# Logits of two dilated-attention steps multiplied together into the halves of a bank

**Profile.** The page is one execution under the profiler, slowest core; times in us unless marked ns, Lnnn a source line. Parts: engine busy times, 40 slices in busy tenths (PEclk is TensorE's granted clock), DMA queues, the critical chain, the costliest instruction groups (busy, mean ns, idle before and its releaser), DMA issues.

```text
span 1899.4 us, 24463 instructions
## 1 busy us (share of the span) xinstructions
PE 1887.4 (99%) x9088; PEld 1560.0 (82%) x9088; DVE 1136.0 (60%) x1470; ACT 622.3 (33%) x846; POOL 140.9 (7%) x141
## 2 busy tenths in 40 slices
PE   9999999999999999999999999999999999999998
PEld 6888888888888888888888888888888888888887
DVE  7787777776666434675642354366766786325533
ACT  6313243343333233334322222323333353212221
POOL 0011002300000011002000000100110120000000
PEclk9999999999999999999999999999999999999999
DMA  4222222332233333222332443322222223332332
GB/s 166 67 78 90 78 67 78 100 100 93 95 99 99 96 114 124 79 85 84 111 95 95 116 119 99 98 89 73 79 72 73 62 69 121 100 100 89 99 100 67
DMA packets 54653, 176.48 MB, mean 93 GB/s; under 512 B 5875, under 2 KB 12291, under 8 KB 54572
## 3 DMA queue, kind: packets, MB, share of 16 engines
q1 hardware_dynamic: 49296, 170.82, 28.2%
q10 hardware_dynamic: 4764, 3.41, 0.8%
q0 software_dynamic: 512, 1.08, 0.2%
HBM read 172.09 MB, written 2.13 MB: 92 GB/s over the span
## 4 chain that ended last, share of the span: by engine, by line
PE 97%; DVE 2%; DMA 0%; issue 0%; ACT 0%; SPq 0%; DVEq 0%
PE ps L516 31%; PE ps L518 30%; PE ps L517 30%; PE ps L972 1%; PE ps L524 1%; PE ps L1001 1%; PE ps L984 1%; PE ps L1002 1%; PE ps L767 0%; DVE wlo L1421 0%; DVE yr L1440 0%; PE ps L1015 0%; DMA raw<-wst 0%; DVE h L2029 0%; DVE gate_a L1678 0%; DVE yr L1441 0%
## 5 line engine op out<-in xcount | busy, mean ns | idle before, releaser
L516 PE MATMUL ps<-xhi,whi 128*128 128x512 f32 x1576 | 624.4, 396 | 0.9 <-DVE xlo L1427 0.6
L518 PE MATMUL ps<-xlo,whi 128*128 128x512 f32 x1576 | 614.5, 390 | 0.0
L517 PE MATMUL ps<-xhi,wlo 128*128 128x512 f32 x1576 | 613.9, 390 | 0.0
L1421 DVE TENSOR_TENSOR wlo<-raw,whi 128x1024 fp32r<-128x1024 f32 x317 | 407.7, 1286 | 220.6 <-ACT whi L1125 220.3
L1125 ACT ACTIVATE whi<-raw 128x1024 fp32r<-128x1024 f32 x317 | 334.1, 1054 | 586.7 <-PE ps L518 530.9
L516 PEld LDWEIGHTS ps<-xhi,whi 128*128 128x128 f32 x1576 | 296.1, 188 | 67.4 <-DVE wlo L1421 3.7
L518 PEld LDWEIGHTS ps<-xlo,whi 128*128 128x128 f32 x1576 | 295.8, 188 | 63.1
L517 PEld LDWEIGHTS ps<-xhi,wlo 128*128 128x128 f32 x1576 | 296.2, 188 | 58.2 <-issue 0.2
L516 PE MATMUL ps<-mh,whi 128*128 128x512 f32 (+1 forms) x528 | 202.3, 383 | 0.0
L517 PE MATMUL ps<-mh,wlo 128*128 128x512 f32 (+1 forms) x528 | 202.0, 383 | 0.0
L518 PE MATMUL ps<-mh,whi 128*128 128x512 f32 (+1 forms) x528 | 202.0, 383 | 0.0
(11 more groups left out here) (332 smaller groups left out, 2011.5 us busy)
## 6 DMA issues: line engine op xcount, KB each, us to landing
raw<-wst SPq DMA_DIRECT2D x317, 512.0 KB, 3.5
h<-xT SPq DMA_DIRECT2D x8, 256.0 KB, 5.9
out<-h SPq DMA_DIRECT2D x8, 256.0 KB, 2.3
oP<-oB POOLq DMA_DIRECT2D x16, 66.0 KB, 2.1
bias_a<-bias_rows ACTq DMA_DIRECT2D x4, 256.0 KB, 4.3
bias_b<-bias_rows ACTq DMA_DIRECT2D x4, 256.0 KB, 4.5
wsf<-wsT ACTq DMA_DIRECT2D x1, 512.0 KB, 3.4
bsb<-bs ACTq DMA_DIRECT2D x1, 512.0 KB, 4.3
```

What stands on the lines that cost most here:

```text
L516: pe.matmul(o, w[0], x[0], start=first, stop=False, **kw)
L517: pe.matmul(o, w[1], x[0], start=False, stop=False, **kw)
L518: return pe.matmul(o, w[0], x[1], start=False, stop=done, **kw)
L1421: dve.tensor_tensor(wlo[:, n % SLOTS, :], raw[:, n % 2, :], whi[:, n % SLOTS, :].bitcast(F32), ALU.subtract).then_inc(s_split, 1)
```

**Old kernel.**

| What | Value |
|---|---|
| Median of 3 runs | 1901.11 us (1900.96 to 1902.65) |
| The profiled execution, its own time | 1901.1 us |
| Its span | 1899.4 us |
| TensorE busy | 1887.4 us, 99% |
| VectorE busy | 1136.0 us, 60% |
| ScalarE busy | 622.3 us, 33% |
| The chain that ended last, by engine | TensorE 97%, VectorE 2% |
| Logits products (line 972) | 288, first start 1276.4 us, last 1517.5 us |
| VectorE idle before it adds the bias (line 1957), for the logits | 27.2 us, 25 times |

**Computes.**

```python
s = jnp.einsum('bnqrhc,bnkrhc->bnrhqk', qb, kc) * (HEAD_DIM ** -0.5)
...
logits = jnp.where(valid[None, :, None, None], s + bias[None, None, None], NEG_INF)

m = jnp.max(logits, axis=-1)
p = jnp.exp(logits - m[..., None])
den = jnp.sum(p, axis=-1)
num = jnp.einsum('bnrhqk,bnkrhc->bnqrhc', p, vc)
```

**Modification.** The logits of steps 2i and 2i+1 are multiplied one behind the other, at the tick ahead of the one that held step 2i. A step's logits of one head take 256 columns, half of a bank: the even step writes the first half of banks 2 and 3, the odd step the second half. VectorE keeps its ticks, but waits until both steps of a pair are multiplied. TensorE waits for VectorE once in a pair. The last four steps stay where they were, one at a time.

```diff
+PAIRED = STEPS - 4
+MULTIPLIED_AT = {}
+for _t, _n in LOGITS_AT.items():
+    if _n >= PAIRED:
+        MULTIPLIED_AT[_t] = (_n,)
+    elif _n % 2 == 0:
+        MULTIPLIED_AT[_t - 1] = (_n, _n + 1)
...
+        def logit_half(n):
+
+            return bank(2, 2).rearrange("p (x h c) -> p x h c", x=2, h=2)[:, :, n % 2, :]
+
+        def bank_logits_done(n):
+
+            return n + 1 if n >= PAIRED else n - n % 2 + 2
...
-                if n:
+                if n % 2 == 0 and n or n > PAIRED:
                     pe.wait_ge(s_dad, n)
...
-                            ins = pe.matmul(bank(2 + x)[:, c], dqk[r, o, a, q], dqk[r, o, b, k], start=i == 0 and (a, b) == (0, 2),
-                                            stop=b == 3, skip_group_check=True)
+                            ins = pe.matmul(logit_half(n)[:, x, c], dqk[r, o, a, q], dqk[r, o, b, k],
+                                            start=n % 2 == 0 and i == 0 and (a, b) == (0, 2), stop=b == 3, skip_group_check=True)
...
-                if tick in LOGITS_AT:
-                    logits(LOGITS_AT[tick])
+                for n in MULTIPLIED_AT.get(tick, ()):
+                    logits(n)
...
-                z = bank(2, 2).rearrange("p (x c) -> p x c", x=2)
-                dve.wait_ge(s_dlo, n + 1)
+                z = logit_half(n)
+                dve.wait_ge(s_dlo, bank_logits_done(n))
```

**Estimate beforehand.** TensorE, busy through the whole attention stage, was taken to bound the kernel. Fourteen pairs saving 3.8 us and exits beside sums or turns saving 0.4 us made 4.2 us, giving 1897.0 us, range 1895.3 to 1900.0 us.

**After the run.** New time over old: 0.9966, so close to no change.

| | Before | After |
|---|---|---|
| Median of 8 runs each | 1901.76 us (1900.9 to 1902.65) | 1895.91 us (1894.21 to 1897.56) |
| Ratio, 95% interval | | 0.9966 (0.9957 to 0.9976) |
| The profiled execution, its own time | 1901.1 us | 1894.24 us |
| Its span | 1899.4 us | 1892.5 us |
| VectorE idle before the bias, for logits | 27.2 us, 25 times | 8.7 us, 8 times |

A forecast was written before the change was run, and what follows sets the result against it.

The forecast's parts named there:

- The main cause: TensorE's attention stage: fewer places where 64-row products stand among 128-row ones; twenty-eight steps become fourteen pairs, saving 3.8 us.
- The term that was mis-sized: Paid per entry of TensorE into logits products: 0.27 us, as 0.09 before the first product, 0.08 inside, 0.10 behind.
- The 0.4 us for pairs beside sums and turns: On TensorE, pairs landing in a tick that already holds sums or turns save about four more exits of 0.10 us.
- The step that failed in kind: In the attention stage, what VectorE and ScalarE gain by having logits earlier is worth nothing by itself.
- The prediction's way to the other side: TensorE waits 0.5 us for VectorE at each of fourteen pairs: 7 us lost, about 1904 us; slower by over 0.2%: 0.05.

**Why the prediction was wrong: right cause, too small a gain.**

The prediction was 1897.0 us, a gain of 4.2 us. Measured were 1895.91 us against 1901.76 us, 0.34% (0.24 to 0.43%). Between the two profiled executions the kernel became 6.9 us shorter, 6.63 us of it in the attention stage, which is the 840 dense products (128x128 by 128x512) that the attention stands among and all between them. Of these, 5.2 us came from fewer places at which logits products interrupt TensorE's stream, 0.7 us from dense products that follow each other a little faster, and 0.7 us from waits of TensorE for VectorE that went.

**The main cause was right.** Each time that TensorE goes from its dense 128-row products to the 64-row products of the logits and back, it pays once. A first logits product starts 323 ns behind a dense one where the next dense one would start after 230 ns; the last is followed after 216 ns by the dense one where the next logits product would follow after 61 ns; and the next dense interval is 337 ns instead of 230 ns. (Of these last 107 ns, 86 ns are lost behind other short products too, where the interval is 316 ns.) Such entries went from 32 to 18, and the products stayed the same. That this carries the gain is shown by a kernel that kept the halves of the banks, VectorE's wait for both steps and the earlier tick of the even step, but multiplied the odd step one tick (six dense products) behind the even one. Its stage was 6.9 us longer than the changed kernel's: 5.3 us with the fourteen entries more, 0.4 us of it in slower dense products behind them, and 1.6 us in a wait of TensorE. Its time was that of the kernel before (ratio 1.0002, 0.9992 to 1.0011). The Trainium skill, in "TensorEngine Tiling (Array Packing)", section "Tiling Modes", says that changing the tiling mode drains TensorE. The trace fits this: the products with the values ("sums"), which use all 128 rows, start 227.5 ns behind a dense product, with no loss on the way in, while logits start 174 ns behind sums, where a transposition of the exponentials (a "turn", 128 rows) starts after 79 ns. But no run changes the rows alone, as logits also alternate between two row groups and two banks; that a drain is what a place pays for is not shown.

**The term that was mis-sized** was the cost of a place. The prediction set it at 0.27 us: 0.09 us before the first product, 0.08 us from there to the next dense start, 0.10 us behind. The outer two held. The inner one is 0.17 us: twelve products that follow twelve others take 0.71 us, not 0.80 us, so 0.88 - 0.71 = 0.17 us are paid once. The 0.80 us came from a step of six compared with a step of twelve, each up to the product behind it. But behind the six came a transposition and not a dense product, and ahead of them stood sums: there the start inside and the way out cost less (0.20 us to the next product instead of 0.22 us, and 162 ns instead of 180 ns in the long interval near the start of the run). The cost of a place is 0.36 us, and 14 times that is 5.0 us instead of 3.8 us; over the whole stage the sorted intervals give 4.95 us by their counts and 0.28 us inside the logits, 5.2 us.

**The 0.4 us for pairs beside sums and turns did not come.** A pair behind a turn cost 1.78 us, as much as one alone among dense products. With the pairs put back to the tick that held the even step before, six runs of logits stood behind sums or turns, in the changed kernel ten; the counts of intervals give a gain of 4.95 us over the kernel before in both.

**A term was missing.** Behind almost every interruption the dense products run a little slower for a while: the intervals of the kernel after, in order behind a turn, are 317, 231, 231, 236, 228, 233, 231 and then 226 to 227 ns. The mean of all but the first followed the number of interruptions in the stage: 230.0 ns with the 75 of the kernel before, 229.6 ns with the 68 of the kernel that did not pair, 229.3 ns with 61 when the pairs stood at the old tick, 229.0 ns with the 58 of the changed kernel. That is 0.73 us between before and after.

**The step that failed in kind** was that earlier logits for VectorE are worth nothing. They were worth 0.67 us: four times TensorE waited ahead of the products with the values, because the split of the values into high and low parts on VectorE stood behind a wait for logits. Splitting the values first in the kernel before took 0.66 us from its stage and made all the intervals ahead of the sums 226 to 233 ns. And the tick sooner protected the pairing: with pairs at the old tick VectorE got its first step later than before the change, since it waits for both, and 1.82 us came back, 1.6 us of it in waits of up to 0.37 us at the same place. Splitting the values ahead of the bias there moved the wait to the next turn (2.36 us), and the stage took 2.50 us more than in the changed kernel. The prediction's way to the other side, stalls of TensorE behind a VectorE that is held for the pair, is thus real, but it shows at the sums and turns and not at the logits, and only where the pair is not moved ahead.

**What to carry to other kernels.**

Count the places where a matmul stream changes between 64-row and 128-row products, not the products: a place cost 0.36 us here, and two groups put together pay it once. Measure the cost of a place from the same group at two lengths in the same surroundings; a group between other short products has other edges. When a consumer has to wait for two things instead of one, try to move both ahead (one tick was worth 1.82 us here), and look at what stands behind that consumer in its own queue, not only at what it makes.

**What was not expected of the hardware.**

Dense products of 512 columns start every 226 to 227 ns in a long run. Behind an interruption of short ones the first interval is 312 to 343 ns, the next six average 229 to 233 ns and the three after those 227 to 229 ns; the means are from the stages before and after. The pattern stands in the traces of all seven kernels; its cause was not tried, and behind one turn of the kernel before all intervals after the first are 226 to 227 ns.
